# A one-core hybrid decoder layer: the mixer's side work is re-paced around one norm, loads and small waits are moved, and the strided operands of attention half 1 are copied to contiguous tiles

### Which function is being tuned?

```python
f = swiglu(rms_norm(x, ffn1_pre_g), ffn1_w_gate, ffn1_w_up, ffn1_w_down)
x = x + 0.5 * rms_norm(f, ffn1_post_g)
proj = rms_norm(x, mix_pre_g) @ w_in                 # q,k,v,z,a,b of DeltaNet; q,k,v of attention
o_a = gdn_mixer(...)                                 # 4 heads x 128, chunked delta rule
o_b = dilated_mixer(qb, kb, vb)                      # 8 heads x 64, (window, dilation) =
                                                     # (128,1), (512,4), (2048,16), ALiBi
x = x + rms_norm(concat([o_a, o_b]) @ w_out, mix_post_g)
x = x + rms_norm(memory_cross_attention(rms_norm(x, mem_pre_g), rms_norm(mem, mem_kv_g), ...), mem_post_g)
f = swiglu(rms_norm(x, ffn2_pre_g), ffn2_w_gate, ffn2_w_up, ffn2_w_down)
x = x + 0.5 * rms_norm(f, ffn2_post_g)
```

### What was edited?

Around `kv1` the norm now runs alone (the mixer's job pauses), its slack of 5 ticks is gone, and one more tick cuts its transposes, so that its 12 ticks equal the 12 that the stage has; it uses the side banks instead of the accumulators. The mixer's job gets fewer ticks in `o0` and more in the second FFN's first two chunks (3 a tile in up and down) and in the last chunk of the first FFN. The loads ahead of the attention of half 1 are reordered (k and v, then the first quarter of q), and get 7 ticks instead of 4. GpSimd copies the strided keys and queries of each head pair to contiguous tiles `k_class` and `q_class`, which the second score matmul reads; the keys as they are lie in `k_asis`. At the front each memory tile has a semaphore of its own, and the first norm's transposes use all eight banks. In the tail one step of the mean square is done ahead of the last matmuls, by the scale of the square and one early operation. In the mixer, an idle tick comes ahead of the third `ab` step, and the output transposes and gating of the previous chunk move one or two ticks later.

```diff
-Q0_SUB = (2, 2, 2, 3, 3, 3, 3, 3)
-SLACK = {2: 10, 3: 4, 4: 4, 5: 10, 6: 5, 7: 4, 8: 10}
-O0_SUB = 3
+Q0_SUB = (2, 2, 3, 3, 3, 3, 3, 3)
+SLACK = {2: 10, 3: 4, 4: 4, 5: 10, 7: 4, 8: 10}
+O0_SUB = (2, 2, 2, 3)
 def mixer_ticks(h):
-    t = [("ab", k, 0) for k in range(3)]
+    t = [("ab", 0, 0), ("ab", 1, 0), ("idle", 0, 0), ("ab", 2, 0)]
     t += [("chunk", l, k) for l in range(TT) for k in range(CHUNK_TICKS)]
     t += [("last", k, 0) for k in range(3)]
-    t += [("load", k, 0) for k in range(4)]
+    t += [("load", k, 0) for k in range(6 + h)]
...
+        k_asis = at("k_asis", [P, 2, 2, TOK], XB)
+        q_class = at("q_class", [P, 2, TOK], XB + 8 * K)
-        PRE_BANKS = [A if q == 6 else SB for q in range(9)]
+        PRE_BANKS = [SB + A] + [SB] * 8
-        mem_in = sem("mem_in")
+        mem_in = [sem(f"mem_in{k}") for k in range(2)]
+        def k_class(p):
+            return flat(k_ring(p)).rearrange("p (r c) -> p r c", r=TT)
...
 # GpSimd: loads and copies
-                    pool.dma_start(k_ring(p)[:, hh, :], k_dram[hh][:, p, :]).then_inc(s, 16)
+                    pool.dma_start(k_asis[:, p % 2, hh, :] if h else k_ring(p)[:, hh, :], k_dram[hh][:, p, :]).then_inc(s, 16)
+            def by_residue(p):
+                pool.wait_ge(attn["kv_in0"] if p % 2 == 0 else attn["kv_in1"], 64 + 96 * (p // 2 + 1))
+                pool.tensor_copy(k_class(p), strided(flat(k_asis[:, p % 2, :, :]))).then_inc(attn["k_class"], 1)
+                pool.tensor_copy(q_class[:, p % 2, :].rearrange("p (r c) -> p r c", r=TT), strided(qbT[:, p, :])).then_inc(attn["k_class"], 1)
...
-                        pool.dma_start(qbT, q_dram[h]).then_inc(attn["q_in"], 16)
+                        if h:
+                            pool.wait_ge(pre_xn, PRE_BASE[6] + TT)
+                            for k2 in range(TT):
+                                pool.wait_ge(x_stored[k2], 16 * 4)
                         kv_load(h, 0)
+                        pool.dma_start(qbT[:, 0, :], q_dram[h][:, 0, :]).then_inc(attn["q_in0"], 16)
                         bias_load(h, 0)
+                        pool.dma_start(qbT[:, 1:4, :], q_dram[h][:, 1:4, :]).then_inc(attn["q_in1"], 16)
                         kv_load(h, 1)
                         bias_load(h, 1)
+                        if h:
+                            pool.wait_ge(attn["q_in0"], 32)
+                            by_residue(0)
+                            pool.wait_ge(attn["q_in1"], 32)
+                            by_residue(1)
                     elif what == "att":
...
+                        if h and u in (13, 21):
+                            by_residue(u // 8 + 1)
...
-            job[0] = both(norm(3, 6), mix_job)
+            job[0] = norm(3, 6)
...
-            x_next(x_dram, 1, 3, 6)
             job[0] = mix_job
             finish()
+            pool.wait_ge(attn["scores"], 2 * UNITS)
+            x_next(x_dram, 1, 3, 6)
...
 # GpSimd: tail
+            for k in range(TT):
+                n = 7 * TT + k
+                pool.wait_ge(end_ssq, k + 1)
+                pool.tensor_scalar(ssq_post[:, n:n + 1], ssq_end[:, k:k + 1], 1.0, 4.0 * EPS, ALU.mult, ALU.add).then_inc(end_sum, 1)
             for k in range(TT):
                 n = 7 * TT + k
                 pool.wait_ge(end_ssq, TT + k + 1)
-                pool.tensor_tensor(ssq_post[:, n:n + 1], ssq_end[:, k:k + 1], ssq_end[:, TT + k:TT + k + 1], ALU.add).then_inc(end_sum, 1)
-                pool.wait_ge(end_sum, k + 1)
-                pool.tensor_scalar(rs_post[:, n:n + 1], ssq_post[:, n:n + 1], 4.0 / D, 4.0 * EPS, ALU.mult, ALU.add).then_inc(post_v, 1)
+                pool.wait_ge(end_sum, TT)
+                pool.tensor_tensor(rs_post[:, n:n + 1], ssq_end[:, TT + k:TT + k + 1], ssq_post[:, n:n + 1], ALU.add).then_inc(post_v, 1)
...
 # TensorE: norm (ScalarE and VectorE yield alike), mixer, attention
                     if k == 0:
                         pe.wait_ge(pre_xn, PRE_BASE[q] + nt)
-                    elif k >= 4:
+                        if q == 6:
+                            pe.wait_ge(delta["out_sbuf"], TT + 2)
+                    elif k >= len(PRE_BANKS[q]):
                         pe.wait_ge(pre_lo, q * KT + k - 3)
...
                     if k % 2:
                         yield
+                    if (q, k) == (6, 5):
+                        yield
...
-                        elif l:
-                            pe.wait_ge(delta["qk_decayed"], n + 1)
-                            output_tr(n - 1, l - 1)
...
                         mm.then_inc(delta["UAU_psum"], 1)
+                        if v == 0 and l:
+                            pe.wait_ge(delta["qk_decayed"], n + 1)
+                            output_tr(n - 1, l - 1)
...
+                        if h:
+                            pe.wait_ge(attn["k_class"], 2 * p + 2)
...
-                        keys = flat(k_ring(p))
                         pe.matmul(out[:, 0:LB], qbT[rows, p, i * P:(i + 1) * P],
-                                  keys[rows, (TT + i - 1) * P:(TT + i + 1) * P], start=True, stop=True)
-                        mm = pe.matmul(out[:, LB:TOK], strided(qbT[:, p, :])[rows, i, :], strided(keys)[rows, i, :],
+                                  flat(k_asis[:, p % 2, :, :])[rows, (TT + i - 1) * P:(TT + i + 1) * P], start=True, stop=True)
+                        mm = pe.matmul(out[:, LB:TOK], q_class[rows, p % 2, i * P:(i + 1) * P], k_class(p)[rows, i, :],
                                        start=True, stop=True)
...
 # the stream of stages on TensorE (ScalarE and VectorE alike)
-            ffn(0, ha, 1, 4, 2)
+            ffn(0, ha, 1, 3, 2)
+            ffn(0, ha, 3, 4, 3, 3)
...
-            job[0] = both(norm(3, 6), mix_job)
+            job[0] = norm(3, 6)
             kv_in(ha, 2)
-            emptied(TURNS["kv1"][-1])
             finish()
             ready(6)
             job[0] = mix_job
-            ffn(1, ha, 0, 1, 3, 2)
-            ffn(1, ha, 1, 2, 2, 2)
+            ffn(1, ha, 0, 2, 3, 3)
```

More of the change, by code:

```diff
@@ L360, in hybrid_layer @@
         attn = {n: sem("a_" + n) for n in (
-            "distance", "log_count", "q_in", "kv_in0", "kv_in1", "bias_in0", "bias_in1", "scores", "max",
+            "distance", "log_count", "q_in0", "q_in1", "kv_in0", "kv_in1", "bias_in0", "bias_in1", "scores", "max",
             "neg_max", "probs", "pT_psum", "pT_sbuf", "out_psum", "out_sbuf", "outT_psum", "outT_sbuf",
-            "stat_out", "stat_in", "merge_diff", "merge_exp", "out_merged", "outT_sum")}
+            "k_class", "stat_out", "stat_in", "merge_diff", "merge_exp", "out_merged", "outT_sum")}
         memo = {n: sem("m_" + n) for n in (
@@ L513, in _ @@
             for k in range(2):
-                sp.dma_start(memx[:, k, :], t["mem"][0][k * P:(k + 1) * P, :]).then_inc(mem_in, 16)
+                sp.dma_start(memx[:, k, :], t["mem"][0][k * P:(k + 1) * P, :]).then_inc(mem_in[k], 16)
             load(cview, wcols(t["mem_wk"], 0))
@@ L638, in norm @@
                 if q is not None:
-                    for k in range(KT // 2):
+                    for k in range(KT // 2 + (q == 6)):
                         yield
@@ L802, in chain @@
                     yield from j
[L804 to L807, removed]
             keep(pool.memset(half_pow[:], -0.5))
@@ L863, in _ @@
             job[0] = mix_job
-            tick(O0_SUB * 8)
+            tick(2 * sum(O0_SUB))
             pool.wait_ge(pe_done, DONE[START["kv1"] - 1])
-            job[0] = both(norm(3, 6), mix_job)
+            job[0] = norm(3, 6)
             for n in range(6):
@@ L936, in chain @@
                     yield from j
[L938 to L941, removed]
             def bank_free(n):
@@ L968, in cgran, with rgroup @@
                         tick()
-            def rgroup(op, n, tiles, sub, act0=None):
+            def rgroup(op, n, tiles, subs, act0=None):
                 xh, xl = op
                 for j in range(n):
+                    sub = subs[j] if isinstance(subs, tuple) else subs
                     i = g[0]
@@ L1034, in norm @@
                         pe.wait_ge(pre_xn, PRE_BASE[q] + nt)
-                    elif k >= 4:
+                        if q == 6:
+                            pe.wait_ge(delta["out_sbuf"], TT + 2)
+                    elif k >= len(PRE_BANKS[q]):
                         pe.wait_ge(pre_lo, q * KT + k - 3)
                     for tt in range(nt):
-                        tr = pe.transpose(PRE_BANKS[q][k % 4][:, tt * P:(tt + 1) * P],
+                        tr = pe.transpose(PRE_BANKS[q][k % len(PRE_BANKS[q])][:, tt * P:(tt + 1) * P],
                                           XN[q][:, tt, k * P:(k + 1) * P], ident[:])
@@ L1171, in qk @@
                     if u == 0:
-                        pe.wait_ge(attn["q_in"], 16 * (h + 1))
+                        pe.wait_ge(attn["q_in0"], 16 * (h + 1))
+                    if u == 8:
+                        pe.wait_ge(attn["q_in1"], 16 * (h + 1))
```

(27 more changed lines are left out.)

### What does the profiler show before the change?

The page is one execution under the profiler, slowest core; times in us unless marked ns, Lnnn a source line. Parts: engine busy times, 40 slices in busy tenths (PEclk is TensorE's granted clock), DMA queues, the critical chain, the costliest instruction groups (busy, mean ns, idle before and its releaser), DMA issues.

```text
span 2555.9 us, 30414 instructions
## 1 busy us (share of the span) xinstructions
PE 2508.2 (98%) x12176; PEld 2061.2 (81%) x12176; DVE 1213.2 (47%) x1927; ACT 924.9 (36%) x1439; POOL 385.8 (15%) x495
## 2 busy tenths in 40 slices
PE   7999999999999999999999989999999999999997
PEld 7888888878888877788887877777888778888886
DVE  5453334652555534468645563344444435533334
ACT  5422224432323243545334232545343424322222
POOL 1450001100222200032212342110020002100001
PEclk9999999999999999999999999999999999999999
DMA  6553333434222233244233234232234234533332
GB/s 198 171 179 104 99 95 112 140 92 138 68 59 69 64 120 95 66 165 118 80 101 108 66 118 148 68 88 63 91 124 132 66 123 158 174 98 99 99 93 72
DMA packets 318620, 276.17 MB, mean 108 GB/s; under 512 B 12752, under 2 KB 266960, under 8 KB 317712
## 3 DMA queue, kind: packets, MB, share of 16 engines
q1 hardware_dynamic: 297856, 204.56, 26.8%
q0 software_dynamic: 19584, 69.66, 7.8%
q10 hardware_dynamic: 1040, 0.00, 0.0%
HBM read 245.81 MB, written 28.38 MB: 107 GB/s over the span
## 4 chain that ended last, share of the span: by engine, by line
PE 92%; DVE 4%; issue 1%; POOL 1%; DMA 1%; ACT 1%; SPq 0%; DVEq 0%; ACTq 0%; POOLq 0%
PE acc L962 17%; PE acc L964 17%; PE acc L963 17%; PE acc L987 9%; PE acc L989 9%; PE acc L988 8%; PE side L1218 2%; PE side L1146 1%; PE side L1116 1%; PE side L1186 1%; PE side L1276 1%; PE side L1308 1%; PE side L1038 1%; PE side L1181 1%; PE side L1201 1%
## 5 line engine op out<-in xcount | busy, mean ns | idle before, releaser
L1903 DVE TENSOR_TENSOR w_lo<-w_raw,w_hi 128x1024 fp32r<-128x1024 f32 x384 | 474.8, 1237 | 578.4 <-ACT w_hi L1458 577.3
L1458 ACT ACTIVATE w_hi<-w_raw 128x1024 fp32r<-128x1024 f32 x384 | 405.6, 1056 | 576.9 <-PE acc L989 322.5
L962 PE MATMUL acc<-ha_hi,w_hi 128*128 128x512 f32 (+2 forms) x968 | 394.7, 408 | 3.4 <-DVE ha_lo L2079 2.3
L962 PE MATMUL acc<-hb_hi,w_hi 128*128 128x512 f32 (+1 forms) x968 | 377.1, 390 | 1.2 <-DVE w_lo L1903 1.2
L964 PE MATMUL acc<-hb_hi,w_lo 128*128 128x512 f32 (+1 forms) x968 | 376.6, 389 | 0.0
L963 PE MATMUL acc<-hb_lo,w_hi 128*128 128x512 f32 (+1 forms) x968 | 376.6, 389 | 0.0
L964 PE MATMUL acc<-ha_hi,w_lo 128*128 128x512 f32 (+2 forms) x968 | 374.1, 386 | 0.0
L963 PE MATMUL acc<-ha_lo,w_hi 128*128 128x512 f32 (+2 forms) x968 | 373.2, 386 | 0.0
L987 PE MATMUL acc<-w_hi,act_hi 128*128 128x512 f32 x688 | 277.8, 404 | 0.4 <-DVE oT L1995 0.3
L989 PE MATMUL acc<-w_lo,act_hi 128*128 128x512 f32 x688 | 268.5, 390 | 0.0
L988 PE MATMUL acc<-w_hi,act_lo 128*128 128x512 f32 x688 | 268.1, 390 | 0.0
(11 more groups left out here) (379 smaller groups left out, 3349.7 us busy)
## 6 DMA issues: line engine op xcount, KB each, us to landing
w_raw<-in_ffn_w_gate SPq DMA_DIRECT2D x88, 512.0 KB, 3.7
w_raw<-in_ffn_w_up SPq DMA_DIRECT2D x88, 512.0 KB, 3.7
w_raw<-in_ffn_w_down SPq DMA_DIRECT2D x88, 512.0 KB, 3.3
w_raw<-in_w_in SPq DMA_DIRECT2D x56, 512.0 KB, 3.7
x_dram<-xbuf POOLq DMA_DIRECT2D x24, 512.0 KB, 3.2
xbuf<-x_dram POOLq DMA_DIRECT2D x24, 512.0 KB, 5.8
w_raw<-in_w_out SPq DMA_DIRECT2D x16, 512.0 KB, 3.3
w_raw<-in_mem_wq SPq DMA_DIRECT2D x16, 512.0 KB, 3.8
```

The lines of the kernel that those rows point to most:

```text
L962: pe.matmul(out, hi[:, k, 0:m], xh[:, k, 0:n], start=(k == 0), stop=False)
L1458: act.activation(w_hi[:, j % RING, :], w_raw[:, j % RING, :], ACT.Copy).then_inc(w_hi_ok, 1)
L1903: dve.tensor_tensor(w_lo[:, j % RING, :], w_raw[:, j % RING, :], w_hi[:, j % RING, :].bitcast(F32), ALU.subtract).then_inc(w_lo_ok, 1)
```

### How long did it take before?

| what | value |
|---|---|
| time, median of 3 (lowest to highest) | 2557.84 us (2556.15 to 2558.34) |
| the profiled execution: its time, its span | 2557.58 us, 2555.9 us |
| TensorE matmul (PE) busy | 2508.2 us, 98% of the span |
| VectorE (DVE), ScalarE (ACT), GpSimd (POOL) busy | 1213.2, 924.9, 385.8 us |
| share of PE in the chain that ended last | 92% |
| granted TensorE clock, mean | 0.994 of full speed |

### What was expected?

TensorE's own stream was taken to bound the kernel almost everywhere. Gains of 11.8 (strided matmul) + 14 (stretch) + 2.5 (small waits) + 2.5 (front, tail) = 31 us, less 4 for new waits: 2557.8 - 27 = 2531 us, range 2523 to 2543.

### Did it help?

Change in run time: -1.4%.

The changed kernel takes 2523.31 us (median of 4, 2521.62 to 2524.02) beside 2558.09 us for the kernel before on the same chip: ratio 0.9862, 95% interval 0.9847 to 0.9878, a gain of 34.8 us. It got faster, as forecast, but by 34.8 us where 27 us were forecast.

A forecast was written before the change was run, and what follows sets the result against it.

The forecast's parts named there:

- what a contiguous operand would cost: Strided score matmul of the attention: contiguous operands bring 64 records from 621 to 436 ns, 11.8 us gained.
- 4 us taken off for new waits: Second FFN: about 20 more mixer ticks, at three a tile, cost some 4 us of new waits.
- The way to a slower kernel that the forecast feared most: Two DeltaNet chunks beside FFN work: 36 ticks each make PE wait about 1 us, copies late; about 2566 us; slower 0.03.
- The stretch around the norm and the attention: 1500 to 1600 us: 11.3 us idle PE and some 7 us lost to low clock; 14 of 18 us gained.
- ready before needed: Copies for the strided score matmul: GpSimd has room and finishes them before their head pair is needed.
- Front and tail: Start and end of the kernel: some 1.5 us of the 11.4 us at the front, about 1 us at the tail.
- Small waits: Mixer: two waits of 2.4 and 1.6 us, of which 2.5 us would be gained.

### Why the gain came, and why it was larger than forecast

The gain was 34.8 us, 7.8 more than the 27 that were forecast.

**The main cause is the stride of the keys in one matmul.** A unit of the attention of half 1 takes its scores from two matmuls, one on adjacent keys and one on every fourth query and key; the change gives the second one contiguous copies. With strided queries and keys put back into that matmul and all else left changed, the kernel took 2538.18 us against 2523.31: 14.9 us of the 34.8, the largest single part. Its record went from 376 ns back to 620. With only the keys strided it was 617 ns, with only the queries 392. The keys are every fourth float32, 16 bytes apart. In the Trainium skill, Advanced Engine Details and Errata, section SBUF Cachelines, a line has 16 bytes, and a different line at each access costs performance. The direction agrees with these runs (376 to 617 ns); no run tried another stride, so that lines are the mechanism is not shown.

**The step that failed: what a contiguous operand would cost.** The forecast took the target, 436 ns, from the neighbouring matmul of the same shape, and so a term of 11.8 us. The mechanism was right and the size was not. That neighbour is the first of its pair, and place costs: with the order of the two swapped, the one on copied operands took 428 ns as the first, and the one on adjacent keys 376 as the second. Its mean of 428 ns in the changed kernel mixes two kinds of record, up to 480 ns for the first of a unit and 376 for the next. The term measured 15.2 us by busy time (34.1 to 18.9), 3.4 us more than forecast. Why the first record of a unit is longer stays open.

**The second miss: 4 us taken off for new waits.** The forecast feared that some 20 more mixer ticks beside the second FFN would make PE wait. From 1500 to 1600 us, where the moved ticks run, PE was busy for 100.00 of 100 us at full clock, and from 1600 to 1900 us it was idle for 1.25 us, which is counted in the sums below. This deduction should have been near nothing. The way to a slower kernel that the forecast feared most, 36 ticks of the mixer that each make PE wait about 1 us, falls by the same numbers.

**The stretch around the norm and the attention was sized right.** Forecast: 14 us back, idle time and low clock together. Traced: idle 11.9 to 4.2 us, and 5.6 us of lost clock regained, 13.3 us. The clock loss was 5.6 and not 7, because an average of 0.93 over 100 us also counts time in which PE did nothing. One reading was wrong: the forecast put 7 us of idle time down to the norm's transposes alone, but for 3.7 us of it PE waited for VectorE in steps of the mixer that ran between them. It went all the same, as the mixer now pauses beside the norm. With the junction after the k, v projection put back as it was, the kernel took 2531.66 us, 8.4 us more. With the loads put back beside strided operands and without copies, it took 2542.77 us, 4.6 us more than with strided operands alone, and PE waited 3.8 us for `v_dram`, the load of the values, again.

**The copies are ready in time, but by little.** The forecast said that they would be ready before needed. In the changed kernel GpSimd ends the first pair's copies at 1617.5 us and the first scores start at 1618.4. In two runs with the same pace (both operands strided, the order swapped) PE waited 0.3 and 0.4 us for them. With the junction put back, the attention came sooner and PE waited 2.1 us. So the moved ticks also pay for the copies, and the parts do not simply add. The three put back one at a time come to 14.9 + 8.4 + 4.6 = 27.9 of the 34.8 us, the 4.6 not clear of the noise by its times alone.

**Front and tail lost 1.8 us, where a gain of 2.5 us was forecast.** The 2.5 us were estimates that no row gave. The first wait, for the norm of the memory tokens, did shrink, 11.4 to 9.8 us, but the next one, for the norm of x, grew from 0.9 to 2.8 us, with a clock of 0.74 and 0.92 behind it: 0.2 us more idle time and 1.3 us of clock. The six other runs had the same front code. In three of them that second wait was 2.7 to 2.8 us with a clock of 0.70 to 0.78 in the 5 us from 25 us, in the other three 1.0 to 1.4 us with 1.00, so it differs between executions. Starting earlier mostly reached the next wait earlier. The tail shed an operation, but lasted 14.2 us after the last matmul against 13.9 before. No run put the edits of the front or the tail back.

**Small waits gave more than the 2.5 us forecast.** The two that the forecast named fell from 2.4 and 1.6 us to 0.2 and 0.9. From 600 to 1460 and 1700 to 1900 us PE's idle time fell from 6.8 to 3.6 us. At 640 to 660 us the clock rose from 0.91 to 1.00 as well, some 1.6 us of the 17.8 busy there. No run isolated the parts of this.

The misses add up: 3.4 + 4 + 2.3 (small waits, 4.8 against 2.5) - 4.3 (front and tail, -1.8 against 2.5) - 0.7 (stretch, 13.3 against 14) = 4.7 us. The gain was 34.8 - 27 = 7.8 us larger than forecast; the last 3.1 us are not placed.

### What carries over to other kernels?

Price a matmul with a strided moving operand by a contiguous one at the same place in its sequence, not just of the same shape; here the place cost 52 ns in the mean and the stride 241. Where copies are cheap on an idle engine, copy the moving operand first: a strided stationary one was nearly hidden here, so the copy of the queries alone bought 16 ns a record. When a wait in front of dense work goes, look at the granted clock behind it and add what it lost there to the wait's price; and when work is only started sooner, look for the next wait it will meet.

### What did the runs show of the hardware?

- A float32 matmul of 64 x 256 with a moving operand at a stride of 16 bytes took 617 ns against 376 contiguous. The weight load of 64 x 128 at the same stride took 314 against 187 ns, and showed in the matmul with only 16 ns.
- The first of two such matmuls in a unit took 428 ns in the mean (376 to 480), the second 376, whichever contiguous operands it had.
- Idle stretches of PE were followed by a lower granted clock in some places and not in others. Behind the wait of 4.4 us in the kernel before it was 0.50, which is 1.2 GHz, for 5 us. Behind the wait for the norm of x at the front it was 0.70 to 0.78 for 5 us in the four runs in which that wait took 2.7 to 2.8 us, and 1.00 in the three in which it took 1.0 to 1.4 us. Behind 1.8 us of idle time at 1480 to 1490 us the kernel after kept 1.00, while the run with strided queries alone showed 0.66 for 5 us.
